# Sample half's recurrent mixer in pairs of blocks, late norms' squares summed on VectorE

**Profile.** The page is one execution under the profiler, slowest core; times in us unless marked ns, Lnnn a source line. Parts: engine busy times, 40 slices in busy tenths (PEclk is TensorE's granted clock), DMA queues, the critical chain, the costliest instruction groups (busy, mean ns, idle before and its releaser), DMA issues.

```text
span 1518.8 us, 22114 instructions; the slowest of 8 cores (1503.6 to 1518.8 us)
## 1 busy us (share of the span) xinstructions
PE 1457.6 (96%) x7197; PEld 683.8 (45%) x7197; DVE 894.4 (59%) x1304; ACT 644.1 (42%) x861; POOL 194.1 (13%) x353
## 2 busy tenths in 40 slices
PE   5987999999999899999999999999999999999997
PEld 4453545444444345344444444444444444444444
DVE  1687777756768646543329947629945435543446
ACT  2695887667777315450121126732035014201023
POOL 4201112112121210011101110011100000101000
PEclk9998999999999999999999999999999999999999
DMA  9996459457356894357455344341424436964303
GB/s 177 173 192 100 102 90 185 74 101 113 65 93 111 180 160 75 70 97 125 86 103 97 64 84 72 56 82 30 70 48 84 78 55 132 185 120 79 75 1 111
DMA packets 50063, 151.68 MB, mean 100 GB/s; under 512 B 5410, under 2 KB 11298, under 8 KB 49444
## 3 DMA queue, kind: packets, MB, share of 16 engines
q0 software_dynamic: 45184, 133.32, 50.8%
q1 hardware_dynamic: 4772, 16.96, 3.3%
HBM read 270.94 MB, written 8.42 MB: 184 GB/s over the span
## 4 chain that ended last, share of the span: by engine, by line
PE 84%; DMA 8%; issue 4%; ACT 2%; DVE 2%; POOL 0%; DVEq 0%; ACTq 0%; POOLq 0%
PE pb L864 37%; PE pb L879 18%; PE pb L729 5%; PE pb L799 4%; PE pb L779 4%; PE pb L615 3%; PE pb L547 2%; PE pb L682 2%; DMA ringF<-ffn_u 2%; DMA ringM<-lru_w_out 2%; PE pb L582 2%; PE pb L634 2%; PE pb L835 1%; DMA ringF<-modw 1%; PE pb L696 1%
## 5 line engine op out<-in xcount | busy, mean ns | idle before, releaser
L864 PE MATMUL pb<-h,ringF 128*128 128x512 bf16 x2624 | 585.0, 379 | 12.0 <-DMA ringF<-ffn_u 9.8
L864 PEld LDWEIGHTS pb<-h,ringF 128*128 128x128 bf16 x2624 | 254.4, 98 | 322.4 <-issue 21.1
L879 PE MATMUL pb<-FS,ringF 128*128 128x512 bf16 x1312 | 294.3, 381 | 0.0
L987 ACT ACTIVATE tff<-pb 128x512 f32<-128x512 f32 x176 | 104.8, 595 | 434.1 <-PE pb L864 427.5
L1393 DVE SCALAR_TENSOR_TENSOR tff<-tff,pb 128x512 f32<-128x512 f32 x176 | 120.6, 685 | 196.9 <-ACT tff L987 196.5
L1404 DVE SCALAR_TENSOR_TENSOR x_fm<-pb,modT,x_fm 128x512 f32<-128x512 f32 x200 | 149.0, 749 | 111.9 <-PE pb L879 110.1
L879 PEld LDWEIGHTS pb<-FS,ringF 128*128 128x128 bf16 x1312 | 127.6, 98 | 153.4 <-issue 5.2
L1397 DVE TENSOR_TENSOR FS<-tff,pb 128x512 bf16<-128x512 f32 x176 | 120.6, 685 | 74.8 <-PE pb L864 72.8
L938 ACT ACTIVATE h<-x_fm 128x1024 bf16<-128x1024 f32 x76 | 77.0, 1048 | 120.1 <-DVE x_fm L1300 78.6
L1155 DVE SCALAR_TENSOR_TENSOR tmpn<-x_fm,amod,rstd 128x512 f32<-128x512 f32 x120 | 86.6, 746 | 31.3 <-ACT rstd L950 26.6
L964 ACT ACTIVATE h<-tmpn,modT 128x512 bf16<-128x512 f32 x120 | 83.3, 718 | 36.7 <-DVE tmpn L1155 36.5
(11 more groups left out here) (205 smaller groups left out, 1484.1 us busy)
## 6 DMA issues: line engine op xcount, KB each, us to landing
ringF<-ffn_g POOLq DMA_DIRECT2D x45, 512.0 KB, 6.1
ringF<-ffn_u POOLq DMA_DIRECT2D x45, 512.0 KB, 6.8
ringF<-ffn_d POOLq DMA_DIRECT2D x36, 512.0 KB, 7.2
ringF<-modw POOLq DMA_DIRECT2D x34, 512.0 KB, 8.4
x_fm<-xin SPq DMA_DIRECT2D x4, 2048.0 KB, 13.5
yout<-x_fm SPq DMA_DIRECT2D x12, 512.0 KB, 3.8
ringM<-lru_in POOLq DMA_DIRECT2D x20, 256.0 KB, 5.7
ringF<-ffn_d POOLq DMA_DIRECT2D x12, 384.0 KB, 5.9
```

The source lines that it names most:

```text
L864: mm = e.matmul(banks[b], lhsT=wv[:, kc, u.j % 2 * 128:(u.j % 2 + 1) * 128], rhs=h[:, kc, tsl(u.tt)], start=(kc == 0), stop=(kc == KC - 1))
L879: mm = e.matmul(banks[b], lhsT=wv[:, jj, u.m % 2 * 128:(u.m % 2 + 1) * 128], rhs=FS[:, jj, tsl(u.tt % 2)], start=(jj == 0), stop=(jj == u. ...
L987: e.activation(out=tff[:, 1 + u.n % 3, :], in_=banks[u.use % 4], func=AF.Tanh, scale=0.5).then_inc(S["f_tanh"], 1)
```

**Starting point.**

| what | number |
|---|---|
| device time, median of 3 | 1523.35 us (1520.74 to 1548.87) |
| the profiled execution's own time | 1520.41 us |
| span in the profile, slowest core | 1518.8 us |
| spans of the eight cores | 1503.6 to 1518.8 us |
| TensorE busy | 1457.6 us (96%) |
| VectorE busy | 894.4 us (59%) |
| ScalarE busy | 644.1 us (42%) |
| matmuls that nobody reads (L547) | 78.8 us busy, x577 |
| TensorE's share of the chain that ended last | 84% |
| DMA's share of that chain | 8% |

**Task.**

```python
for i in range(DEPTH):                       # two layers, D_MODEL 1024
    h = rmsnorm(x, norm_mix[i]) * (1.0 + m[:, 1]) + m[:, 0]
    if i % 2 == 0:                           # recurrent mixer
        xb, y = jnp.split(h @ w_in, 2, axis=-1)
        y = jax.nn.gelu(y)
        xb = conv_centred(xb, conv_w, conv_b)            # width 4
        r, ig = sigmoid(block-diagonal gates of xb)      # 2 directions
        a = jnp.exp(-LRU_C * r * softplus(-lam))
        bx = jnp.sqrt(-jnp.expm1(2.0 * log_a)) * (ig * xb)
        hf, hb = forward scan, backward scan             # h = a*h + bx
        out = ((hf + hb) * y) @ w_out
    else:                                    # chunk MLP mixer
        u, v = jnp.split(jax.nn.gelu(h @ w_in + b_in), 2, axis=-1)
        v = layernorm(v); mixed = w_s @ v per 128-token chunk + b_s
        out = (u * mixed) @ w_out
    x = x + m[:, 2] * out
    h = rmsnorm(x, norm_ffn[i]) * (1.0 + m[:, 4]) + m[:, 3]
    x = x + m[:, 5] * ((silu(h @ w_gate) * (h @ w_up)) @ w_down)
y = rmsnorm(x, final_norm)
# rmsnorm: x * rsqrt(mean(x*x, -1) + EPS) * g ; m = silu(cond) @ mod_w + mod_b
```

**Patch.** Round 2 of the recurrent mixer, which went block by block, goes in pairs of blocks as rounds 0 and 1 do, and the two buffer sets are exchanged: block 7 now has the one in `reg`. The reload of tiles 2 and 3 moves from GpSimd's queue, after the last product, to SyncE's queue, after block 6's product. Its four token pieces per tile go alternately, and the last of them waits also for block 7's gate matmuls. From norm 6 on (13 of 19), VectorE adds up the eight squares in float32, writes the sum as a bfloat16 head and a bfloat16 rest, and TensorE has two matmuls against ones in the place of eight. The order of the four compute engines in `PLAN` is written anew, with 633 unread matmuls.

```diff
@@ names of semaphore values @@
 def n_y(r, c, i=0):
-    return 40 * r + 10 * (c // 2) + c % 2 + 1 if r < 2 else 80 + 10 * c + i + 1
+    return 40 * r + 10 * (c // 2) + c % 2 + 1 if r < 2 else 80 + 20 * (c // 2) + 2 * (c % 2) + i + 1
...
+SUMMED = 6
...
         def set_of(r, c):
-            return SETS[c % 4 if r == 0 else c % 3 if r == 1 else 4 + c % 2]
+            return SETS[c % 4 if r == 0 else c % 3 if r == 1 else 5 - c % 2]
@@ pe_stats @@
-            e.wait_ge(S["n_sq"], 4 * k + 4)
-            for kc in range(KC):
-                mm = e.matmul(banks[b], lhsT=onesB[:], rhs=h[:, kc, tsl(tt)], start=(kc == 0), stop=(kc == KC - 1))
+            if k >= SUMMED:
+                e.wait_ge(S["n_sp"], k - SUMMED + 1)
+            else:
+                e.wait_ge(S["n_sq"], 4 * k + 4)
+            parts = 2 if k >= SUMMED else KC
+            for kc in range(parts):
+                mm = e.matmul(banks[b], lhsT=onesB[:], rhs=h[:, kc, tsl(tt)], start=(kc == 0), stop=(kc == parts - 1))
@@ pe_mixer, act_mixer, dve_mixer @@
-                step = 2 if r < 2 else 1
+                step = 2
@@ new stream C on VectorE @@
+        def dve_sums(e):
+
+            done = 0
+            for k in range(SUMMED, len(NORMS)):
+                tt, acc = NORMS[k][2], rstd[:, k % 2, :]
+                if NORMS[k - 2][0] < 2:
+                    e.wait_ge(S["n_tm"], n_t(k - 2, 7))
+                else:
+                    e.wait_ge(S["fin_ok"], 8 * (NORMS[k - 2][2] + 1))
+                for kc in range(1, KC):
+                    e.wait_ge(S["n_sq"], 4 * k + kc // 2 + 1)
+                    if kc > 1:
+                        e.wait_ge(S["n_ac"], done)
+                    e.tensor_tensor(out=acc, in0=h[:, 0, tsl(tt)] if kc == 1 else acc, in1=h[:, kc, tsl(tt)], op=ALU.add).then_inc(S["n_ac"], 1)
+                    done += 1
+                    yield
+                e.wait_ge(S["n_ac"], done)
+                e.tensor_copy(out=h[:, 0, tsl(tt)], in_=acc).then_inc(S["n_ac"], 1)
+                done += 1
+                e.wait_ge(S["n_ac"], done)
+                e.tensor_tensor(out=h[:, 1, tsl(tt)], in0=acc, in1=h[:, 0, tsl(tt)], op=ALU.subtract).then_inc(S["n_sp"], 1)
+                yield
@@ pool_late (GpSimd's queue) @@
             e.wait_ge(S["ms_ok"], 24)
-            for i in range(8):
-                tt, q = 2 + i // 4, i % 4
-                e.dma_start(out=x_fm[:, tt, 2 * q:2 * q + 2, :], in_=d_xin[tt][:, 2 * q:2 * q + 2, :]).then_inc(S["xq%d" % i], 16)
-                yield
             e.dma_start(out=wsT, in_=d_cm_w_s).then_inc(S["ws"], 16)
@@ sync_all (SyncE's queue) @@
+            e.wait_ge(S["ms_ok"], n_c(2, 6))
+            for q in range(4):
+                for tt in (2, 3):
+                    if (tt, q) == (3, 3):
+                        e.wait_ge(S["yg_mm"], g_last(2, 7))
+                    e.dma_start(out=x_fm[:, tt, 2 * q:2 * q + 2, :], in_=d_xin[tt][:, 2 * q:2 * q + 2, :]).then_inc(S["xq%d" % (4 * tt - 8 + q)], 16)
             e.wait_ge(S["ms_ok"], 24)
```

More of the change, by code:

```diff
@@ L206, in n_y @@
 def n_y(r, c, i=0):
-    return 40 * r + 10 * (c // 2) + c % 2 + 1 if r < 2 else 80 + 10 * c + i + 1
+    return 40 * r + 10 * (c // 2) + c % 2 + 1 if r < 2 else 80 + 20 * (c // 2) + 2 * (c % 2) + i + 1
 def n_g(r, c, k):
-    return 40 * r + 10 * (c // 2) + 4 * (c % 2) + 3 + k if r < 2 else 80 + 10 * c + 3 + k
+    return 40 * r + 10 * (c // 2) + 4 * (c % 2) + 3 + k if r < 2 else 80 + 20 * (c // 2) + 8 * (c % 2) + 5 + k
 ROUNDS = [(0,), (1,), (2, 3)]
@@ L237, in before @@
         return (0, c + 4) if c < 3 else (1, c - 3)
-    return (1, 7) if c == 0 else None if c == 1 else (2, c - 2)
+    return None if c == 0 else (1, 7) if c == 1 else (2, c - 2)
 def n_res(k, m):
@@ L329 @@
     "pe": """
[L330 to L337, removed]
@@ L338 @@
-        F M F2 M3 F M F2 M2 F M F M F M F M F6 M3 F2 M15 F M F11 M F81 M F15 M F112 M F28
+        D Z28 D Z45 D Z22 D Z2 P Z6 D Z22 D Z22 D Z22 D Z8 D Z13 P7 M P M P3 M3 P M P M3 P M4 P7 M2 P M3 P M2 Z3 M3 D Z17 D Z38 D Z6 M Z2 M Z3 M Z3 M Z3 M Z3
+        M Z3 M Z2 M3 D Z25 D Z23 D Z14 M Z18 D Z5 M Z5 P M3 D Z9 D F2 M D2 F M F D P7 D P M P M P D P M P D M P M3 P M2 P M2 P M F6 P F P F P M2 Z5 F P M2
+        Z28 M Z3 F Z3 M Z3 F Z3 M Z3 F Z3 M Z3 F Z3 M P M P F5 P F2 M3 F M2 Z9 M Z4 F2 D F M2 Z2 F M2 Z2 F2 D F Z6 F M2 Z9 M Z3 M Z3 M Z3 M F3 D Z10 M Z2 D M
@@ new lines @@
+        Z18 F2 P Z8 F2 Z5 F7 Z27 P Z26 F8 P8 Z8 P8 Z5 F M2 P M2 P F5 P F4 P F P M2 F M2 P M2 F M2 P F P F2 M2 F M2 P M2 F M2 P M2 P F2 P F2 P F P F Z16 M3 F
+        M P F P F4 M F M2 F M2 F M2 D F M2 F M2 F M2 F M3 P F P F P F P F P Z17 F2 M3 D P M F2 P F P F2 M2 F M2 Z9 M Z3 M Z3 M Z3 M Z3 M F M2 F M2 D F M F2
+        M2 P F P F P F P2 F2 M3 P M D F5 M2 F M2 F M2 F M2 D F M2 F M2 F M2 D F3 D F5 D F D F15 M6 F10 M6 F2 M4 F4 M F16 D F3 M5 F14 M F D F7 M2 F2 D F6 M3
+        F2 D F9 D M2 F2 D F3 D F5 D F D F5 D F5 M3 F2 D F6 M3 F2 D F6 M3 F2 D F2 M5 F M2 F M2 F2 M F M2 F M D F2 M3 D F M F2 M2 D M F M F2 M2 D F M D M F3 M3
@@ L339 @@
+        F M F2 M2 F6 M3 F2 M15 F3 M F16 M F32 M F15 M2 F7 M19 F M2 F M2 F2 M F M2 F M F2 M2 F M F M F M F M2 F M F2 M3 F M F2 M2 F M F M F M F M F5 M3 F2 M15
+        F3 M F15 M F71 M F17 M F106 M F26
     """,
     "act": """
-        S N7 M53 N M N3 M5 N M N M N M N M N M5 N M2 N M2 N2 M N2 M4 N M8 N M5 N M2 N M2 N M2 N6 M2 F M11 F M F M6 F M7 F M5 F2 M4 F M3 N2 M N2 M3 N M2 N2 M
-        N2 M N2 M N22 M N2 M N4 F V F V M2 F M2 V M2 F V M6 F M3 F M F M3 F M2 V M2 V M13 V M2 F V M6 F M3 F M2 F M2 V M2 F V M9 F M F M4 V M2 F V M7 F M3 F
@@ L343 @@
-        M F M4 F M5 V M F M V M2 V M F V M2 F M4 F M26 F3 N F N F4 N F N F N F N2 F N23 F5 N7 F N2 F N3 F N F N M N3 F N3 F N2 F2 M3 F3 M2 F5 M3 F4 M3 F4 M3
-        F3 M15 F2 M2 F4 N5 F N2 F N2 F N3 F N4 F N F N14 F N2 F N2 F N3 F N4 F N F N M N F N3 F N3 F N M18 F M F M2 F2 M2 F M F M F M6 N4 F N F N2 F N3 F N4
-        F N3 F N F N2 F N2 F N3 F N F18 N6 F N F N2 F N F35 N4 F N F5 N12
+        S N7 M55 N3 M N M3 N M N2 M2 N2 M N2 M N M N M24 N M N2 M2 N M2 N M N M N M N M N M N M N M N M N M7 F M4 F2 M F M10 F M4 F2 M4 F M4 N4 M3 N M2 N2 M
@@ new lines @@
+        N2 M N2 M N20 M2 N4 M N2 M N2 V F V F M6 F M2 V2 F M2 F M10 V M F M2 V M F M4 F M4 V2 M7 F M4 F M4 F M9 F V M V M3 F M2 F M2 F V2 M F M3 F M9 F M4 F
+        M7 F M2 V M2 V F M V M F M2 V F M F M27 F7 N F5 N15 F N13 F N F3 N12 F N F3 N M N6 F N2 F3 M3 F3 M2 F5 M3 F4 M3 F4 M3 F2 M5 F M10 F M2 F4 N4 F2 N F
+        N2 F N3 F N4 F N3 F N12 F N F3 N F N2 F N3 F N4 F N3 F3 N M F N3 F N3 F N2 F M19 F M10 F M2 F4 N4 F2 N F N2 F N3 F N4 F N3 F3 N F N2 F N6 F12 N4 F N3
+        F N F N F4 N F31 N4 F2 N F4 N12
@@ L346 @@
     """,
     "dve": """
-        S N8 D2 N6 P7 M P3 M P5 M P M3 P M3 P M2 P M3 P4 M P M17 D M2 D M2 N2 M N4 M D2 N2 M4 P M5 P M P F3 P2 F2 P2 F P M F P2 M F P2 M P M2 N2 M N M N M N2
-        M N2 M2 P M2 F P M F P4 M4 F M3 F M2 F M2 F M F P F P2 F2 P2 M4 F M3 F M2 F M D M F D M F4 N2 F N2 F2 N2 F M N2 M3 F M3 F M3 N2 F N2 F N2 F N2 F5 P
-        N2 P N4 P N2 P F3 P F P F P F2 P M2 F3 M3 F M P M F M P F5 P M2 F3 M F M P M F M P M F M F2 P M2 F3 M2 P M F M P M F M F3 P M2 F M3 P M P M F M F4 P
@@ L351 @@
[L351 to L354, removed]
@@ L355 @@
-        F M2 F M2 F M2 F M4 F M3 F M2 F M2 F M2 F M F M F M F2 M4 F M F M15 F2 N2 F N F N F N F N2 F N F5 N2 F N F2 N F N2 F N F N F70 N5 F N F2 N F2 N F N3
-        F N F2 N F N F N F N F106 N3 F N F2 N F N F N F N F15 N F N F2 N F2 N13
+        S N8 D2 N6 P7 M P3 M P5 M P3 M P2 M10 P3 M P M20 D M N2 D M N6 M D P3 M P D P M P M P M P M P M P M P M5 F4 P F P F M P M F P M F P M P M4 N2 M N M N
+        M N P N2 P M N P3 M3 F M F2 M F2 M F M3 F M F M2 P2 F2 M4 F M F2 M F M F M F D M2 D M2 F3 N2 F N2 F N F N F M F N2 M9 N2 F4 N2 F N F N2 F N F P2 N4 P
@@ new lines @@
+        N4 P F2 P F P F P F M F M P F3 P F M2 P F2 P F2 P M3 F M F M P M F M2 F M F2 M F M F M F P F2 M F M F3 M2 P F P F2 M P M2 F M F2 M P M2 P M F2 M F M2
+        F M F P F M2 F3 M2 F2 P F P F M3 P M F M F2 M3 F M P F M F M F M F3 M F M F3 M F M F6 M F D M F D F M2 F M F2 M F2 M F2 M F2 M F M F M F M F2 M4 C M
+        F M F9 M C M C M4 C F C F M4 C F C F C F4 N F N F N F N F N F N F N F2 N C5 F2 C3 M2 N4 M N2 M N2 C5 F3 C F C F C F2 N6 F N2 C5 F3 C F C F C F2 N4 F
+        N4 F28 D F D F30 M8 F M4 F M4 F M F M2 F M5 F M3 F M2 F M5 F M3 F M F M6 F M2 F M2 F D M2 F M3 D M2 F M2 F M2 F M5 F M3 F M F M4 F M F M F M F M F2
@@ new lines @@
+        M5 F2 M3 C M4 C2 M4 C2 M4 C3 F4 N2 F N F N F N F N2 F N F C F2 C3 F C F2 C2 F C F5 N F N F N F N F N F N F N F2 N F C5 F3 C F C F C F3 N2 F N F N F N
+        F N2 F N F C F2 C3 F C F C F C F C F2 N2 F N F N2 F N F N2 F3 M8 F M4 F M4 F M F M2 F M5 F M3 F M F M2 F M4 F M4 F M2 F M4 F M3 F M2 F M5 F M2 F M2 F
+        M2 F M5 F M2 F M3 F M F M3 F M F M F M F M3 F M F M3 C M4 C2 M4 C2 M4 C3 F4 N2 F N F N F N F N2 F N F C F2 C3 F C F C F C F C F2 N2 F N F2 N F N F N2
```

(14 more changed lines are left out.)

**Predicted.** TensorE was taken to bound the kernel nearly everywhere the change acts. From about 1521 us, less 16.9 (sums) and 3 (reload), plus 2 (sums' cost) and 3 (unread matmuls), came 1506 us, between 1495 and 1522 us 8 times in 10.

**Effect.** Run time stayed within half a per cent, up by 0.31%.

The changed kernel takes 1527.31 us (median of 15 runs) where the kernel before takes 1523.35 us in the same series. The ratio is 1.0031, with a 95% interval of 1.0022 to 1.0040: slower by a third of a per cent, and outside the predicted range. Some runs of every kernel fall into a slower state, and all ratios here are of the other runs alone, so a ratio is not quite the quotient of two medians. The slowest core's span is 1525.5 us against 1518.8 us.

A forecast was written before the change was run, and what follows sets the result against it.

The forecast's parts named there:

- The step that failed: Round 2 of the recurrent mixer: pairs lighten ScalarE and VectorE, but TensorE hardly waits for them there; no time counted.
- The sums: Thirteen norms: 78 fewer ones matmuls take 16.9 us off TensorE; the longer path before the two left costs 2 us.
- The unread matmuls: In the new order: 56 more at 0.114 us each, 6.4 us unless they fall into waits; half, 3 us, charged.
- The reload: Seam after round 2, TensorE idle 6.6 of 60 us: an earlier reload on another queue returns about 3 us.
- The way to the other side: FFN and mixer bank releases delayed: 13 norms wait 1.7 us more each, 22 us, ending near 1526 us; no own chance.

**Why the prediction was wrong.**

The prediction was 1506 us, between 1495 and 1522; measured were 1527.31 us against 1523.35 us before, by the ratio 0.31% more (interval 0.22% to 0.40%).

**The main cause: round 2 in pairs delays the end of the mixer, and the seam behind it runs out of cover.** Round 2 is the sample half's part of the recurrent mixer; the seam is the stretch from there over the output projection to the next layer's work, and cover is the independent matmul work left to fill it. After TensorE's last gate matmul, ScalarE and VectorE have to finish the whole last group of blocks. With one block that took 21.0 us until the last product, with two 42.8 us (medians of eight cores). TensorE did FFN work of the prompt half meanwhile, 43 us of it up to the output projection where it had been 22 us. The sample half's next FFN work needs its norms, and these came when the prompt's was used up. So TensorE waited 7.1 us for an output weight and 7.1 us for the second norm, then for more, and the granted clock stood at 1.2 GHz for 20.5 us in one piece on the slowest core, where it had been 6.8 us before. The part of TensorE's work around this seam took 187.9 us in place of 170.9. With round 2 block by block again, its buffer sets, order and later reload as before, and the sums kept on eleven norms, the kernel took 1510.8 us, a ratio of 0.9915 to before; the same kernel with pairs had 1.0032. The difference is some 18 us, of which the seam's part is 12.7. That run undoes the pairs together with their order, the exchange of the buffer sets, the moment of the reload and 26 unread matmuls (3.0 us at most). The narrower one, with only the last pair split, had the 21.0 us chain and 9.6 us less at the seam, but lost 6 us in front of it and came to a ratio of 0.9976. So what is shown as the cause is the pairs together with the order that they need. That the length of the last group's chain is the mechanism rests on the traces: the chain was 42.7 to 42.9 us in every run with the last pair and 21.0 us in every run without it, and the seam's part took 187 to 189 us in the ones and 171 to 178 us in the others.

**The step that failed** was that pairs lighten ScalarE and VectorE where TensorE hardly waits, and so change nothing. It looked at busy time and at TensorE's waits inside the round. It didn't follow the last group from its last gate matmul to the product that starts the output projection, which was in the trace of before: one block took 21 us, so two would take about twice that, and the FFN work under it is finite. The runs showed 42.8 us, and 17.0 us more for TensorE's work around the seam, where the prediction had a gain of 3 us. The rest of the change, without the pairs and what goes with them, took 1510.8 us, inside the range that was predicted for the whole; that is luck in part, as a gain of 9.6 us early in the run, told below, stood in no term of the sum.

**The sums: right, and perhaps a little too large.** They replace six of a norm's eight ones matmuls by adds on VectorE. The prediction took 16.9 us off TensorE and 2 us of cost. With the sums left out of the changed kernel, the time rose by 12 us (ratio 1.0110 against 1.0031), so the net gain was about 12, give or take 6, and 15 is not excluded. In the part where TensorE is full, nine norms lost 54 matmuls, 11.7 us at 0.216 us, and that part became 11.8 us shorter: there the price is exact. On the first two sample norms, those at the seam, it was worth nothing: with their sums left out the kernel took 1525.3 us, no different. The second of these norms in the changed kernel, ScalarE's squares and then VectorE's last adds:

```profile
608.17 2.93 ACT L948 ACTIVATE h<-x_fm 128x1024 bf16<-128x1024 f32 x3
...
612.91 1.05 ACT L948 ACTIVATE h<-x_fm 128x1024 bf16<-128x1024 f32 x1
...
614.71 1.48 DVE L1194 TENSOR_TENSOR rstd<-rstd,h 128x512 f32<-128x512 f32 x2
...
616.82 0.69 DVE L1201 TENSOR_TENSOR h<-rstd,h 128x512 bf16<-128x512 f32 x1
```

The last square ends at 614.0 us and the ones matmuls start at 617.7 us, 3.7 us later, where the prediction allowed 2.1 us. One ScalarE square covers two of the eight slices, so two adds and not one wait for the last of them, and VectorE was busy with FFN work until 614.8 us. Of the 7.1 us of wait, then, some 3.5 us are the sums'; the rest stayed when they were left out (3.6 us).

The Trainium skill, in "TensorE: Matmul & The Clock Gate", section "Part 1: The HAM clock gate", gives 215.7 ns from start to start for 512 columns at 2.4 GHz; by that rule 54 matmuls are an estimated 11.6 us, and the trace agrees with its 0.216 us.

**The unread matmuls: undersized, and on one side missed.** The prediction charged 3 us for 56 more. In the first 110 us of common work, all matmuls but the unread ones and the norms' (176 to 186 us of time), there are 18 fewer, and seven of eight cores kept 2.4 GHz where the kernel before had 10.2 or 13.7 us at 1.2 GHz on every core: this part took 176.4 us in place of 186.0, a gain of 9.6 us that no term of the sum had. Then, in the parts up to 200 and up to 380 us of that work, 43 and 31 more follow, 8.4 us at 0.114 us each, and the two parts that hold them became 6.3 and 4.7 us longer. Whether the early gain is owed to where the unread matmuls stand or to the order around them, no run tells.

**The reload: no gain.** The prediction expected 3 us from an earlier reload on another queue. In the changed kernel it wasn't early: it waits for block 6's product, which in a pair comes only 3.5 us before block 7's, and so went out at 527.2 us, where it had been 515.4 us. Where it did go out early, at 500.4 us with only the last pair split, FFN weights behind it came late and TensorE waited 3.2 and 4.3 us for them on the slowest core. The kernel before with only the queue of the reload changed had a ratio of 1.0010 (0.9995 to 1.0025). There the output weights stood in one queue with the next mixer's constants, and one was still waited for (1.0 to 6.0 us). With three weights put ahead of the constants the changed kernel's wait for a weight fell from 7.1 to 4.6 us (medians of eight cores) and its time didn't move clear of noise (ratio 1.0026, 1.0007 to 1.0044): the norm behind it was waited for 7.1 us as before.

**The way to the other side** that the prediction named, 13 norms with 1.7 us of new wait each, would have given 1526 us. That the time came out near this is luck: the sums pay about 12 us, and the loss is at the seam, from which that way out took nothing.

**What to carry to other kernels.**

When one half's element-wise chain is hidden under the other half's matmuls, grouping its blocks in pairs doubles what is left after the last group's matmuls (21.0 to 42.8 us here). Follow the last group from its last matmul to the instruction that the next stage waits for, and count how much independent matmul work is left to cover that and the stage behind it. And where several waits stand in a row at such a seam, shortening one of them (a weight's, a norm's) can leave the time as it was, as it did here twice.

**What the runs showed of the hardware that I had not expected.**

The clock made the seam dearer than its waits. In the changed kernel the slowest core had 7.1 us of wait, small matmuls of one row in float32, and one more wait of 1.4 us, and the granted clock was 0.65, 0.50 and 0.82 in the three stretches of 10 us from 610 to 640 us, long after TensorE was busy again (10.0 of 10 us from 630 to 640). All eight cores had 17.1 or 20.5 us at 1.2 GHz at this place in a single piece; in the run with round 2 block by block the pieces there were 3.4 or 6.8 us. So the work behind such a gap pays too: with their eight ones matmuls kept, the second norm's lasted 3.57 us behind the gap, and 1.89 us in the run block by block, which had none. The gap is not all of it, though. In the kernel before the same small matmuls stood in a run without a gap, and the clock fell there as well, for 6.8 us from 604.5 us on on the slowest core. How much of the long piece is owed to the wait and how much to the small matmuls right behind it, no run tells.
